# Gated linear attention in one layer of a trunk: attention weights times tokens, scans for the gates, and a window of 96 tokens

**Profiler page.** How to read it: one execution, slowest core, us unless ns; L and a number is a source line. 1 busy time by engine, 2 the same in 40 slices (tenths; PEclk the granted TensorE clock), 3 DMA queues, 4 the chain that set the end, 5 groups by cost and what they waited for, 6 DMA issues and landing times.

```text
span 395.7 us, 5029 instructions; the slowest of 8 cores (392.7 to 395.7 us)
## 1 busy us (share of the span) xinstructions
PE 376.2 (95%) x1966; PEld 278.8 (70%) x1966; DVE 255.0 (64%) x304; ACT 225.2 (57%) x336; POOL 11.8 (3%) x17
## 2 busy tenths in 40 slices
PE   4699999999999999899999999999998999999995
PEld 3168886788998878678888888899897364443334
DVE  0676889767677999989889888256996152221002
ACT  0876898446436898689988686056885330010000
POOL 1000020001000000000000000001110000000000
PEclk9599999999999999999999999999998999999999
DMA  7999896633467979999999999999999999999901
GB/s 187 299 325 350 282 335 215 192 106 106 124 197 206 310 241 282 329 341 345 343 339 349 322 342 325 340 349 343 347 343 345 344 322 317 356 344 343 340 22 28
DMA packets 19207, 111.55 MB, mean 282 GB/s; under 512 B 3040, under 2 KB 5216, under 8 KB 6384
## 3 DMA queue, kind: packets, MB, share of 16 engines
q1 hardware_dynamic: 19184, 111.23, 85.0%
HBM read 110.96 MB, written 0.26 MB: 281 GB/s over the span
## 4 chain that ended last, share of the span: by engine, by line
PE 79%; DVE 8%; ACT 5%; issue 4%; DMA 3%; SPq 1%; DVEq 0%; POOL 0%; ACTq 0%; POOLq 0%
PE ps L1144 15%; PE ps L1137 15%; PE ps L1139 15%; PE ps L1138 15%; DMA xt<-x_t 3%; ACT prod L687 2%; PE ps L1370 2%; PE ps L1157 2%; PE ps L1123 2%; PE ps L1416 2%; PE ps L1201 1%; DVE prod L1015 1%; PE ps L1214 1%; PE ps L1408 1%; PE ps L1216 1%
## 5 line engine op out<-in xcount | busy, mean ns | idle before, releaser
L737 DVE TENSOR_TENSOR w_lo<-raw,w_hi 128x2048 fp32r<-128x2048 f32 x56 | 127.9, 2296 | 14.8 <-ACT w_hi L489 14.8
L489 ACT ACTIVATE w_hi<-raw 128x2048 fp32r<-128x2048 f32 x56 | 105.8, 1910 | 24.2 <-PE ps L1139 15.9
L1137 PE MATMUL ps<-w_hi,hx_hi 128*128 128x512 f32 x160 | 65.6, 410 | 1.3 <-DVE hx_lo L941 1.3
L1139 PE MATMUL ps<-w_lo,hx_hi 128*128 128x512 f32 x160 | 63.3, 395 | 0.0
L1138 PE MATMUL ps<-w_hi,hx_lo 128*128 128x512 f32 x160 | 63.2, 395 | 0.0
L1137 PEld LDWEIGHTS ps<-w_hi,hx_hi 128*128 128x128 f32 x160 | 30.1, 188 | 7.8 <-issue 2.0
L1139 PEld LDWEIGHTS ps<-w_lo,hx_hi 128*128 128x128 f32 x160 | 30.1, 188 | 7.1
L1138 PEld LDWEIGHTS ps<-w_hi,hx_lo 128*128 128x128 f32 x160 | 30.1, 188 | 6.3 <-issue 0.5
L625 ACT ACTIVATE end_junk<-ps 128x512 f32<-128x512 f32 x6 | 3.6, 598 | 43.4 <-PE ps L1408 33.4
L915 DVE COPY y<-ps 128x512 f32<-128x512 f32 x6 | 4.1, 690 | 35.2 <-PE ps L1144 26.0
L1139 PE MATMUL ps<-w_lo,mid_hi 128*128 128x512 f32 x64 | 25.4, 397 | 0.0
(11 more groups left out here) (228 smaller groups left out, 601.3 us busy)
## 6 DMA issues: line engine op xcount, KB each, us to landing
raw<-stream SPq DMA_DIRECT2D x92, 1024.0 KB, 19.5
raw_hi<-stream SPq DMA_DIRECT2D x8, 1024.0 KB, 27.0
xt<-x_t SPq DMA_DIRECT2D x4, 512.0 KB, 12.6
xk<-x_tok SPq DMA_DIRECT2D x3, 512.0 KB, 13.7
xk_win<-x_tok SPq DMA_DIRECT2D x1, 512.0 KB, 14.3
sq_const<-squares SPq DMA_DIRECT2D x1, 384.0 KB, 15.4
w_lr<-w_lr_in SPq DMA_DIRECT2D x1, 320.0 KB, 4.8
mask_in<-masks SPq DMA_DIRECT2D x1, 288.0 KB, 13.5
```

Source lines behind the costliest of these rows:

```text
L489: nc.scalar.activation(w_hi[i % SPLIT][:, :], raw[SLOTS[i][0]][:, :], ACT.Copy).then_inc(s_hi, 1)
L737: nc.vector.tensor_tensor(w_lo[SLOTS[i][0]][:, :], raw[SLOTS[i][0]][:, :], w_hi[i % SPLIT][:, :].bitcast(fp32), ALU.subtract).then_inc(s_l ...
L1137: nc.tensor.matmul(out, hi, cols(i, a, 0, c, n), start=start, stop=False)
L1139: return nc.tensor.matmul(out, hi, cols(i, a, 1, c, n), start=False, stop=stop)
```

**Starting point.**

| what | us |
|---|---|
| median of three timed runs | 411.13 |
| lowest and highest of the three | 398.98, 426.4 |
| span of the profiled execution, slowest core (core 7) | 395.7 |
| spans of the eight cores | 392.7 to 395.7 |
| busy over the span: PE, DVE, ACT | 376.2, 255.0, 225.2 |

**Reference program.**

```python
z = h @ w_in
sc_x, sc_b, sc_c, q, k, v, g_out, gk_lr = split_cols(z, AB_SPLIT)
y_a = sc_b * causal_depthwise_conv(sc_c * sc_x, w_sc)
gk = gk_lr @ w_gk2 + b_gk2
...
gh = heads(jax.nn.log_sigmoid(gk) / GLA_GATE_NORM, GLA_DK)
# per chunk of 64 frames, per head
b = jnp.cumsum(gc, axis=2)
o_inter = jnp.einsum('bhik,bhkv->bhiv', qc * jnp.exp(b), S)
attn = jnp.einsum('bhik,bhijk,bhjk->bhij', qc, decay, kc)
o = o_inter + jnp.einsum('bhij,bhjv->bhiv', attn, vc)
S_new = S * jnp.exp(b_last)[..., None] + jnp.einsum(
    'bhjk,bhjv->bhkv', kc * jnp.exp(b_last[:, :, None, :] - b), vc)
...
o = rms_norm(o, norm_g) * jax.nn.silu(g_out)
```

**Change tried.** The window that is carried is cut from 128 to 96 tokens (W); the queries keep 128. The low-rank product runs in high and low parts, its first two steps ahead of chunk 0 and the rest behind it, and the token norms reach it through a small product. Keys and gates are computed channel by token for all 512 tokens; the decays are prefix sums by a scan on VectorE, backward from the window for the past, in place of products with triangular matrices. The decayed queries times the past keys and the scores form one matrix of attention weights A for each head (4 tiles of 128 tokens by 96), A is multiplied with the raw tokens (AX) and the result with Wv, which stands last among the chunks of the input projection (14 to 17); v, G and the state are gone. The seven levels begin at i = 7. Slots for five more chunks open together once AX is done. The diff, cut to its core:

```diff
-W = P
+W = 96
...
+V_CHUNK = 14
+LATE_CHUNKS = [V_CHUNK + RAW + n for n in range(5)] + [WHOLE_FROM + FROM_HI - 1 + n for n in range(SPLIT)] + [OWN_FROM + FROM_TAPS - 1 + n for n in range(3)]
+LATE_KB = [44, 52, 60, 68, 28] + [None] * SPLIT + [0, 16, 8]
...
-GROUPS = ["k", "q", "sc_x", "sc_c", "sc_b", "v0", "v1", "gate0", "gate1"]
+GROUPS = ["k", "q", "sc_x", "sc_c", "sc_b", "gate0", "gate1", "v0", "v1"]
...
+O_BANK = (4, 7, 0, 1)
...
-                        sp.wait_ge(s_mix_lo, 5)
+                    sp.wait_ge(s_ax_ps, KT)
...
+            def gates(i):
+                if i == 1:
+                    act.wait_ge(s_lr_n, 1)
+                    nc.scalar.activation(lr_hl[:, :], lr_n[:, :], ACT.Copy).then_inc(s_lr_hi, 1)
+                    for h in range(HEADS):
+                        act.wait_ge(s_gk_low, h + 1)
+                        nc.scalar.activation(softp[:, h, :], ps[:, 4 + h, :], ACT.Abs, bias=vcol("b_gk", h)).then_inc(s_gk_abs, 1)
+                    act.wait_ge(s_gk_abs, HEADS)
+                    nc.scalar.activation(softp[:, :, :], softp[:, :, :], ACT.Exp, scale=-1.0).then_inc(s_softplus, 1)
+                    act.wait_ge(s_softplus, 1)
+                    nc.scalar.activation(softp[:, :, :], softp[:, :, :], ACT.Ln, bias=1.0).then_inc(s_softplus, 1)
...
+                    act.wait_ge(s_run, 2 * HEADS)
+                    act.wait_ge(s_run_end, 1)
+                    nc.scalar.activation(e_past[:, :, :], run_past[:, :, :], ACT.Exp, scale=-1.0 / GATE_NORM).then_inc(s_e_past, 1)
+                    act.wait_ge(s_lr_ps, 1)
+                    nc.scalar.activation(q_dec[:, :, :], run_win[:, :, P - W:], ACT.Exp, scale=-1.0 / GATE_NORM).then_inc(s_e_win, 1)
...
+                if i == V_CHUNK - 1:
+                    act.wait_ge(s_scores, LEVELS + 1)
+                    nc.scalar.activation(a_hi[:, WIN, :, :], scores[:, :, P - W:], ACT.Copy, scale=r_sq[:, WIN:]).then_inc(s_a_hi, 1)
+                if i == V_CHUNK:
+                    for kt in range(KT):
+                        act.wait_ge(s_ax_ps, kt + 1)
+                        nc.scalar.activation(flat(ax_hi[:, kt, :, :]), ps[:, 5 + kt % 2, 0:HEADS * W], ACT.Copy, scale=vcol("mix_pre", kt)).then_inc(s_ax_hi, 1)
+                    act.wait_ge(s_r_q, 1)
+                    for half in range(2):
+                        nc.scalar.activation(gate[:, half * CN:(half + 1) * CN], ps[0:W, half, :], ACT.Silu, scale=r_q[0:W, :]).then_inc(s_ev["gate"], 1)
...
+            def gates(i):
+                if i == 1:
+                    dve.wait_ge(s_lr_ps, 1)
+                    dve.wait_ge(s_r_row_ps, 1)
+                    nc.vector.tensor_copy(r_q[0:W, :], ps[0:W, 6, 0:1]).then_inc(s_r_q, 1)
+                    nc.vector.tensor_copy(lr_n[:, :], ps[0:RANK_ROWS, 5, :]).then_inc(s_r_row, 1)
+                    dve.wait_ge(s_r_row, 1)
+                    nc.vector.tensor_tensor(lr_n[:, :], ps[0:RANK_ROWS, 4, :], lr_n[:, :], ALU.mult).then_inc(s_lr_n, 1)
+                    dve.wait_ge(s_lr_hi, 2)
+                    at = slice(QUAD, QUAD + RANK)
+                    nc.vector.tensor_tensor(lr_hl[at, :], lr_n[at, :], lr_hl[at, :].bitcast(fp32), ALU.subtract).then_inc(s_lr_lo, 1)
+                    for h in range(HEADS):
+                        dve.wait_ge(s_gk_ps, h + 1)
+                        nc.vector.tensor_scalar(low[:, h, :], ps[:, 4 + h, :], vcol("b_gk", h), 0.0, ALU.add, ALU.min).then_inc(s_gk_low, 1)
+                    split(AHEAD)
+                    nc.vector.memset(run_past[:, :, WIN * P - 1:], 0.0).then_inc(s_run_end, 1)
+                    dve.wait_ge(s_softplus, 2)
+                    dve.wait_ge(s_gk_low, HEADS)
+                    for h in range(HEADS):
+                        from_end = lambda t, first, n: bass.AP(t.tensor, t[:, h, first:first + 1].offset, [t.ap[0], [-1, n]])
+                        n = WIN * P - 1
+                        nc.vector.tensor_tensor_scan(from_end(run_past[:, :, :], n - 1, n), from_end(softp[:, :, :], n, n), from_end(low[:, :, :], n, n),
+                                                     0.0, ALU.add, ALU.subtract).then_inc(s_run, 1)
+                        nc.vector.tensor_tensor_scan(run_win[:, h, :], softp[:, h, WIN * P:], low[:, h, WIN * P:], 0.0, ALU.add, ALU.subtract).then_inc(s_run, 1)
...
-                if i == 7:
-                    for t in range(TILES - 1):
-                        dve.wait_ge(s_decay, t + 1)
-                        dve.wait_ge(*((s_k_out, t) if t else (s_k_first_out, 1)))
-                        nc.vector.scalar_tensor_tensor(kd[:, t, :], kd[:, t, :], r4[:, t:t + 1], softp[:, t, :],
-                                                       ALU.mult, ALU.mult).then_inc(s_k_decayed, 1)
-                    for t in range(TILES - 1):
-                        dve.wait_ge(s_kd_hi, t + 1)
-                        nc.vector.tensor_tensor(kd_lo[:, t, :], kd[:, t, :], kd_hi[:, t, :].bitcast(fp32), ALU.subtract).then_inc(s_kd_lo, 1)
...
-                lv = i - 8
+                lv = i - 6
...
+                if i == V_CHUNK - 1:
+                    dve.wait_ge(s_a_hi, TILES)
+                    nc.vector.scalar_tensor_tensor(a_lo[:, WIN, :, :], scores[:, :, P - W:], r_sq[:, WIN:], a_hi[:, WIN, :, :].bitcast(fp32),
+                                                   ALU.mult, ALU.subtract).then_inc(s_a_lo, 1)
+                if i == V_CHUNK:
+                    for kt in range(KT):
+                        dve.wait_ge(s_ax_hi, kt + 1)
+                        nc.vector.scalar_tensor_tensor(flat(ax_lo[:, kt, :, :]), ps[:, 5 + kt % 2, 0:HEADS * W], vcol("mix_pre", kt),
+                                                       flat(ax_hi[:, kt, :, :]).bitcast(fp32), ALU.mult, ALU.subtract).then_inc(s_ax_lo, 1)
...
+            def low_rank(kt):
+                pe.wait_ge(s_hx_lo, kt + 1)
+                if kt:
+                    nc.tensor.matmul(ps[0:3 * QUAD, 4, :], w_lr_hl[:, kt, 0:3 * QUAD], hx_lo[:, :, kt, :], start=False, stop=False)
+                last = nc.tensor.matmul(ps[0:RANK_ROWS, 4, :], w_lr_hl[:, kt, :], hx_hi[:, :, kt, :], start=kt == 0, stop=kt == KT - 1)
+                if not kt:
+                    nc.tensor.matmul(ps[0:3 * QUAD, 4, :], w_lr_hl[:, kt, 0:3 * QUAD], hx_lo[:, :, kt, :], start=False, stop=False)
+                return last
...
-                    pe.wait_ge(s_w_lr_gained, 1)
-                    for kt in range(KT):
-                        pe.wait_ge(s_xt[kt // 2], 16)
-                        last = nc.tensor.matmul(ps[0:RANK_ROWS, 4, :], w_lr[:, kt, :], xt[:, :, kt, :], start=kt == 0, stop=kt == KT - 1)
+                    pe.wait_ge(s_w_lr_lo, 1)
+                    for kt in range(2):
+                        low_rank(kt)
+                if i == 1:
+                    for kt in range(2, KT):
+                        last = low_rank(kt)
                     last.then_inc(s_lr_ps, 1)
...
-                    pe.wait_ge(s_gates, 2)
                     pe.wait_ge(s_k_t, 1)
+                    pe.wait_ge(s_q_t, 1)
                     for hd in range(HEADS):
-                        last = nc.tensor.matmul(ps[:, 4, hd * P:(hd + 1) * P], g_tok[:, WIN, hd * P:(hd + 1) * P], tri, start=True, stop=True)
-                    last.then_inc(s_b_ps, 1)
-                    pe.wait_ge(s_q_t, 1)
-                    pe.wait_ge(s_g_12, 1)
-                    for t, later in enumerate((g_12[:, :], g_tok[:, 2, :], None)):
-                        last = nc.tensor.matmul(ps[:, 5 + t, :], after, g_tok[:, t, :], start=True, stop=later is None)
-                        if later is not None:
-                            last = nc.tensor.matmul(ps[:, 5 + t, :], all_g, later, start=False, stop=True)
-                        last.then_inc(s_decay_ps, 1)
...
-                if i in (8, 9):
-                    pe.wait_ge(s_xk_lo, TILES - 1)
-                    pe.wait_ge(s_kd_lo, TILES - 1)
-                    for kt in range(4 * (i - 8), 4 * (i - 8) + 4):
-                        if kt > 1:
-                            pe.wait_ge(s_g_lo, kt - 1)
-                        for t in range(TILES - 1):
-                            at = slice(kt * P, (kt + 1) * P)
-                            out = ps[:, 5 + kt % 2, :]
-                            nc.tensor.matmul(out, xk_hi[:, t, at], kd_hi[:, t, :], start=t == 0, stop=False)
-                            nc.tensor.matmul(out, xk_lo[:, t, at], kd_hi[:, t, :], start=False, stop=False)
-                            last = nc.tensor.matmul(out, xk_hi[:, t, at], kd_lo[:, t, :], start=False, stop=t == TILES - 2)
-                        last.then_inc(s_g_ps, 1)
-                if i == 14:
-                    pe.wait_ge(s_state, 2)
+                if 0 <= i - PAST_AT < WIN:
+                    t = i - PAST_AT
+                    pe.wait_ge(s_k_decayed, 1)
+                    pe.wait_ge(s_q_decayed, 1)
+                    if t > 1:
+                        pe.wait_ge(s_a_lo, t - 1)
```

(126 more changed lines are left out.)

486 lines of the change are left out of this document (198 added, 288 removed).

**After the run.** Faster: a run takes 0.73% less time than it did.

The changed kernel is 0.73% faster: the ratio of its time to that of the kernel before is 0.9927, with a 95% interval of 0.9903 to 0.9951, which is 2.9 us of 398 (0.0073 times 398). The span of the profiled execution fell from 395.7 to 392.1 us (core 7 and core 0, the slowest of each).

The account below looks back on a forecast made before the run. TensorE was taken to set the pace up to about 155 us. 21 us off and at most 2 from 96 tokens, less 8 of waits and perhaps 3 for chain and tail, net 12 from 398.98: 387 us, range 376 to 400.

Parts of the forecast that it names:

- What goes off TensorE, 21 us: Up to about 155 us: products taken off TensorE's path, less about 3 us added, make 21 us.
- The v products: TensorE, up to about 155 us: 48 of 512 columns at 0.23 us go, 11.0 us.
- prefix and decays: TensorE, up to about 155 us: the window's prefix and five decay products go, about 1 us each, 5.5 us.
- scores and state: TensorE, up to about 155 us: scores times v and queries times state go, eight times 0.43, 3.5 us.
- the products with the raw tokens: TensorE, up to about 155 us: G (72 of 512 columns) becomes AX (96 of 384), no difference.
- the low-rank product: TensorE, up to about 155 us: perhaps 4 of its 8.2 us go, as sixteen products at 0.23 us.
- the additions: TensorE, up to about 155 us: past scores and norm rows are added, about 3 us.
- The cut to 96 tokens, at most 2 us in transposes and small copies: Saves at most 2 us in transposes and small copies; the 512 weight columns still go through.
- TensorE waits 1 us in each of nine chunks for VectorE, 8 us: Between i = 5 and 13: TensorE waits about 1 us per chunk for VectorE, 8 us with the evictions.
- The chain of gates and the tail, "perhaps 3 more": Gates, exponentials and scans before the split of chunk 5, plus the tail behind Wv, cost perhaps 3 us more.
- VectorE is free for a fifth of the time: Up to about 155 us, while TensorE sets the pace, VectorE is free for a fifth of the time.
- The other side, scans that cost several times an elementwise pass: Such scans starve the splits by 20 us more, giving 407 us; chance 0.08 of slower by over 2%.

**Why the prediction was wrong.**

It forecast 387 us (376 to 400) and a gain of 12 us from 399. The time fell to about 395 and the gain is 0.73%, 2.9 us. The main cause of the small gain: the scans of the new gate arithmetic end only at 60.2 us, behind a chain that starts with the last raw tokens at 30.2, and 44.7 us of VectorE's work that TensorE needs stand behind them in one full stretch of 46 us. Up to the output projection TensorE gives back 17.7 of the 18.5 us taken off it, and with 2.0 us from the first MLP that makes 2.8 us, close to the 2.9 measured. The prediction took 21 off, added 2 and gave 11 back: the first was 2.5 us too large, the last 6.7 too small. With exponential and logarithm left out, which moves the scans 5.1 us forward and touches nothing of VectorE's, the kernel took 6.4 us less; with the computation kept, the norm rows and gate products moved earlier and the parts of chunk 2 and of the gate weights taken out of the chain, it took 6.4 us less too, at 0.9765 of the kernel before.

- **What goes off TensorE, 21 us: right but for 2.5.** The v products (11.0 said, 11.3 measured), prefix and decays (5.5, 5.1), scores and state (3.5, 3.3) and the products with the raw tokens (G before, A times the tokens now; no difference, 16.8 us both) held. Off by a little: the low-rank product, 4 said, 2.1 measured (chunk 0 starts only 4.9 us earlier, after a wait of 4.4 us for its low part, and 2.8 us of the product now stand behind it), and the additions, 3 said, 3.6 measured.
- **The cut to 96 tokens, at most 2 us in transposes and small copies: right in size, not in place.** The first MLP takes 98.40 us instead of 100.36. The small transposes between its chunks give 0.6 us of that (eight times 0.28 us instead of 0.36), but the products, which were to stay as they were, give about 1.3: 24 of them take 5.55 to 5.61 us instead of 5.68 to 5.70 in the first half, and 192 take 44.4 instead of 45.0 in the second. Why they start closer is not shown.
- **TensorE waits 1 us in each of nine chunks for VectorE, 8 us: right in kind, not in size or place.** VectorE is as full as was said, 44.7 of 46 us, but the waits inside the levels are 2.8 us. Its lack was paid at once, in front of chunk 4. With 5.3 us of VectorE's level work cut the stretch shrank by 2.9 us and the time by about 2.3.
- **The chain of gates and the tail, "perhaps 3 more": the step that failed.** It cost 8.0 us of waiting, 2.1 us of half clock behind it and 1.3 us for the low-rank rows, 11.4 in all where 3 was said; the tail behind Wv cost nothing (the transposes at 135.75 us follow without a gap). The prediction priced the arithmetic in the chain, not when it could start. In the kernel before the gate products stand at 34.50 us, between chunks 0 and 1, and their exponential and logarithm run beside products for keys and queries; here they stand at 44.94 us, since the norms now go into the rows ahead of them, and the scans need all of the logarithm. With the low part of chunk 4 moved ahead of the scans the same chain held TensorE at the next place.
- **One wait is not one price.** This is not in the prediction: removing that wait by itself, with the low part of chunk 4 made ahead of the scans, wins nothing that the times show (0.9915 of the kernel before, against 0.9927), because the next link, the query copy, is behind the same scans (5.2 us of waiting). It shared a buffer with the scans' input; with a buffer of its own, made ahead of the scans together with the low part of chunk 4, and with the parts of chunk 5 moved up, the kernel took about 3 us less.
- **VectorE is free for a fifth of the time.** Still true on average, with 107.3 us of work in 136 (109.5 before); but 15.7 us of the free time lie before the scans, where most of the work that follows can't be done, as it hangs on them.
- **The clock.** Unforeseen, 4.1 us more at 1.2 GHz: ten products of chunk 0, ahead of which TensorE is now idle for 4.4 us where the low-rank product used to run, and ten of chunk 4 after 8 us of idle time (0.43 us apart, granted clock 0.50). Of the latter 2.1 us only some 0.4 could have been won: the query copy, which TensorE needs next, is done at 66.88 us, and TensorE takes it at 67.28.
- **The other side, scans that cost several times an elementwise pass:** per element a scan costs twice as much (2.1 ns against 1.1), and all eight take 4.8 us, so this didn't come true.

What stays open: why the times moved by 6.4 us where the chain moved by 4.5 us (its beginning moved) and 5.0 (no exponential and logarithm). The interval of these differences is some 2 us, and they go by way of the kernel before, whose mean was 398.0 us when the changed kernel was timed, but 399.3 and 399.9 beside the other kernels. The bare times, 395.4 us for the changed kernel and 390.8 and 390.0 for these two, differ by 4.6 and 5.4 us, close to the chain. A kernel that computes the same with both the beginning and the end of the chain moved was not run.

**What to carry to other kernels.**

When work moves off the bounding engine, ask when the engine that feeds it gets its inputs, not only how much it has to do: some 108 us on VectorE left TensorE no idle time to speak of when they were spread under its products, and when 44.7 of them hung on one set of scans TensorE stood 8 us at one place. Measure the distance from link to link of such a chain on every core; here, in the changed kernel, it repeats to 0.1 us behind the gates, while whole times scatter by 1%, and it tells a moved wait from one that is gone. And before a wait is priced, look at what stands second in line behind the same event. Then see whether the feeding engine stays busy once work is taken off it: with 7.1 us less to do, VectorE's stretch shrank by only 1.4.

**What the runs showed of the hardware.**

- Scans on VectorE, in fp32: 0.93 us for 383 elements and 0.40 for 128, so 2.1 ns more for each element; an elementwise product of 1536 takes 1.75 us, 1.1 ns each:

```profile
58.92 0.93 DVE L768 TENSOR_TENSOR_SCAN run_past<-softp,low 128x383 f32<-128x383 f32 x1
59.77 0.40 DVE L770 TENSOR_TENSOR_SCAN run_win<-softp,low 128x128 f32<-128x128 f32 x1
...
62.27 1.75 DVE L776 TENSOR_TENSOR k_past<-k_past,e_past 128x1536 f32<-128x1536 f32 x1
```

The Trainium skill, page "DVE: opcode table, instruction layouts, handler registers and perf-mode slots", section "6. Datapath and trigger behaviour", says that the built-in tensor_tensor_scan runs at half throughput; the trace agrees, with 2.1 against 1.1 ns.

- Each table load on ScalarE in this chain, one for the exponential and one for the logarithm, takes 1.28 us, and the next operation starts right behind it:

```profile
48.94 1.28 ACT L524 ACT_TABLE_LOAD   x1
50.23 1.92 ACT L524 ACTIVATE softp<-softp 128x2048 f32<-128x2048 f32 x1
```

The Trainium skill, page "ScalarE: Activation LUTs", section "What ACT_TABLE_LOAD costs", gives about 1283 ns and another 1380 ns for a drain, 2.66 us for a switch. The first figure agrees; of the second this trace shows nothing, the last operation before ends at 48.93 us.

- The tokens landed up to 7 us apart between cores and executions (the last norm starts at 26.9 to 33.9 us), and since the chain behind them is fixed, this passes into the stage: in the changed kernel the last norm starts at 27.01 us on core 2 and at 30.49 on core 5, and the products of A with the tokens at 103.80 and 106.48.
